# First block's attention: every second step in the order values, turn, scores, with the maximum of these steps behind the copy

## The chip, the cores and the metric

One Trainium2 chip, one core. The time is device microseconds of one execution, the median of the runs. In the text PE is TensorE, DVE is VectorE, ACT is ScalarE and POOL is GpSimd; SP issues the weight transfers.

## What is computed

Two transformer blocks of two layers each, 256 tokens, model width 1024, all in float32. Only the attention of the first block is touched. Each of its layers has three kinds of heads that end in the same softmax over keys and values:

```python
s = concatenate([q @ k.T, q @ k_ctx.T]) * scale        # 8 heads
s_win + bias, s_ctx                                     # 4 heads with a window and a bias
p = softmax(s)
w = p[:, :, 0] - lam * p[:, :, 1]                       # 4 heads whose output is a difference of two maps
o = p @ v  (or w @ v)
```

The first layer does it for the 256 tokens (512 keys: tokens and context) and for the 256 context rows (256 keys); the second layer for the tokens alone.

## The kernel before, in words

Every matmul of the projections is done as three (high and low parts of both sides), and PE runs them back to back almost everywhere. The engines run their own instruction streams in order and meet through semaphores; the orders are written out by hand.

The attention (`pair_attention`, one version for each engine) goes in steps. A step is 128 query rows of two heads. The first layer has 40 steps, the second 20. Two pairs of heads are of the difference kind and come first: each query tile takes two steps there, one for each map. The other six pairs take one step for each query tile. In the first layer a pair of heads has two query tiles of 512 keys and two of 256 keys (the context rows), in this order, so its steps run 512, 512, 256, 256, and of the difference kind four of 512 and four of 256. In the second layer all steps have 512 keys. The last two pairs add a bias in their steps of 512 keys. A step of 512 keys is called big here, one of 256 keys small.

One step `g` passes through these stations:

- scores (PE, L830): two heads side by side on different rows of the array, into PSUM banks `2*(g%2)` and the next; with a bias, four more matmuls against the identity (L833). It waits for the exponentials of step `g-2`, which free the banks.
- maximum (DVE, L1826): one `tensor_reduce` over both banks.
- exponentials (ACT, L1286): two activations with the row sums, into `probs[g%4]`.
- reciprocal (DVE, L1831), then the scaling of both rows of weights (POOL, L677).
- turn (PE, L844): four or eight transposes into banks 4 and 5. It waits for the scaling and for both copies of step `g-1`.
- copies out of PSUM: the even head by ACT (L1278), the odd head by DVE (L1837), into `probsT[g%2]`. Each waits for the turn and for values of step `g-2`.
- values (PE, L859): eight or sixteen matmuls, the two heads side by side on different columns of the array. It waits for both copies of its own step.

After the last step of a pair, its output is rounded by ACT (L1292) and its rest taken by DVE (L1841). After the last step of a difference pair, ACT copies and squares (L1299, L1300), PE sums (L877), ACT takes a logarithm and an exponential (L1311, L1322), DVE scales (L1846), ACT rounds (L1326) and DVE takes the rest (L1820).

The stations of different steps are interleaved by slots. In slot `i` PE issues scores of step `i`, turn of step `i-3`, values of step `i-4`; ACT issues the copy of step `i-3` and the exponentials of step `i`; DVE issues the maximum of step `i`, the reciprocal of step `i-1` and the copy of step `i-3`; all before the work of pair ends. POOL scales in the order of the steps.

Of the kernel before, what the change touches and what calls it, by code (L numbers as in the profile page):

```python
# [23 lines left out]
ALU = mybir.AluOpType  # L24
ACT = mybir.ActivationFunctionType
AX = mybir.AxisListType
# [122 lines left out]
def build_program(nc, io):  # L149
# [3 lines left out]
    with ctx:  # L153
# [3 lines left out]
        def sb(name, shape, dtype=F32, at=None):  # L157
            size = 4 * int(np.prod(shape[1:]))
            size = -(-size // 32) * 32
            if at is None:  # L160
                at = top[0]
                top[0] += size
            return nc.alloc_sbuf_tensor_at(name, [P] + list(shape[1:]), dtype, offset=base + at)
# [22 lines left out]
        hmax = sb("hmax", [P, 2, 2])  # L186
# [117 lines left out]
        ps = ctx.enter_context(nc.psum_tensor("ps", [P, 8, BANK], F32))  # L304


        def sem(name):
            return ctx.enter_context(nc.semaphore(name))
# [54 lines left out]
        pair_s = sem("pair_s")  # L363
        pair_max = sem("pair_max")
# [97 lines left out]
        for l in range(2):  # L462
            for f in ("ffn1", "mix", "ffn2"):
# [3 lines left out]
                n = norms["pre_" + f, l]  # L467
# [57 lines left out]
        def pair_steps(l):  # L525
            out, tiles = [], 4 if l == 0 else 2
            for idx, p in enumerate(PAIRS):
                maps = 2 if p >= 6 else 1
                for qt in range(tiles):
                    for m in range(maps):  # L530
                        out.append(PairStep(l, len(out), idx, qt, m, qt == tiles - 1 and m == maps - 1))
            assert len(out) == PAIR_STEPS[l]
            return out
# [40 lines left out]
        def head_chunk(l, i):  # L574

            st, j = (S[f"k{l}"], i) if i < 5 else (S[f"q{l}"], i - 5)
            return st, Step(0, j, 8), (st.g0 + j) % 4, head_tiles(l)[i]
# [120 lines left out]
        def _(pe):  # L698
# [123 lines left out]
            def pair_attention(l):  # L822
                def scores(st):

                    if st.g >= 2:
                        pe.wait_ge(pair_exp, st.g - 1)
                    b = 2 * (st.g % 2)
                    for qi, ki in ((0, 0), (0, 1), (1, 0)):
                        for c in range(2):
                            last = pe.matmul(ps[:, b + c, 0:st.nk], st.q[c][qi], st.k[c][ki], start=not (qi or ki), stop=qi == 1)  # L830
                    if st.bias:
                        for c in range(2):
                            last = pe.matmul(ps[:, b + c, 0:TX], ident[:], st.bias[c], start=False, stop=True,  # L833
                                             skip_group_check=True)
                    last.then_inc(pair_s, 1)

                def turn(st):
                    pe.wait_ge(pair_scaled, st.g + 1)
                    if st.g >= 1:
                        pe.wait_ge(even_copied, st.g)  # L840
                        pe.wait_ge(odd_copied, st.g)
                    for c in range(2):
                        for k0 in range(0, st.nk, P):
                            last = pe.transpose(ps[:, 4 + c, k0:k0 + P], probs[:, st.g % 4, c, k0:k0 + P], ident[:])  # L844
                    last.then_inc(pair_pt, 1)

                def values(st):

                    pe.wait_ge(even_copied, st.g + 1)
                    pe.wait_ge(odd_copied, st.g + 1)  # L850
                    if l == 0 and st.g == 0:
                        pe.wait_ge(mod_ready, 2)
                    if st.first and st.idx in (2, 3):
                        pe.wait_ge(diff_ln, 2 * l + st.idx - 1)
                    if st.first and st.idx >= 4:
                        pe.wait_ge(pair_l, 6 * l + st.idx - 3)
                    for kt in range(st.nk // P):
                        for c in range(2):
                            last = pe.matmul(ps[64 * c:64 * c + 64, st.bank, st.qt * P:(st.qt + 1) * P],  # L859
                                             v_tok[:, st.k0 // P + kt, st.v[c]:st.v[c] + 64],  # L860
                                             probsT[:, st.g % 2, c, kt * P:(kt + 1) * P],
                                             start=st.opens and kt == 0, stop=st.closes and kt == st.nk // P - 1)
                    last.then_inc(pair_pv, 1)

                run = pair_steps(l)
                n, tq = len(run), T1 if l == 0 else TX
                for i in range(n + 7):
                    if i < n:
                        scores(run[i])
                    if 3 <= i < n + 3:  # L870
                        turn(run[i - 3])
                    if 4 <= i < n + 4:
                        values(run[i - 4])
                    if 6 <= i < n + 6 and run[i - 6].last and run[i - 6].diff:
                        st = run[i - 6]
                        pe.wait_ge(diff_sq, 2 * l + st.idx + 1)
                        pe.matmul(ps[:, st.bank, 0:tq], blocks[:, 0, :], rtmp[:, 0].rearrange("p a t -> p (a t)")[:, 0:tq],  # L877
                                  start=True, stop=True).then_inc(diff_ms, 1)
# [13 lines left out]
            for l in range(2):  # L892

                tq = T1 if l == 0 else TX
                n = norms["n1", l]
# [85 lines left out]
                pe.wait_ge(swap_ready, l + 1)  # L981
                pe.wait_ge(bias_ready, l + 1)
                pair_attention(l)
                pe.wait_ge(pair_l, 6 * (l + 1))
                pe.wait_ge(diff_l, 2 * (l + 1))
# [3 lines left out]
                n = norms["n2", l]  # L989
# [672 lines left out]
        def _(dve):  # L1662
# [148 lines left out]
            def pair_attention(l):  # L1811
                tq = T1 if l == 0 else TX
                crs = rtmp[:, 1].rearrange("p a t -> p (a t)")[:, 0:tq]
                run = pair_steps(l)
                n = len(run)
                for i in range(n + 7):
                    if 9 <= i and i - 9 < n and run[i - 9].last and run[i - 9].diff:
                        st = run[i - 9]
                        dve.wait_ge(diff_h, 2 * l + st.idx + 1)
                        dve.tensor_tensor(hL[:, st.p, 0:tq], csum[:, 0:tq], hH[:, st.p, 0:tq].bitcast(F32),  # L1820
                                          ALU.subtract).then_inc(diff_l, 1)
                    if i < n:
                        st = run[i]
                        dve.wait_ge(pair_s, st.g + 1)
                        b = 2 * (st.g % 2)
                        dve.tensor_reduce(hmax[:, st.g % 2, :], ps[:, b:b + 2, 0:st.nk], AX.X, ALU.max,  # L1826
                                          negate=True).then_inc(pair_max, 1)
                    if 1 <= i < n + 1:
                        st = run[i - 1]
                        dve.wait_ge(pair_exp, st.g + 1)  # L1830
                        dve.reciprocal(hinv[:, st.g % 4, :], hsum[:, st.g % 4, :]).then_inc(pair_inv, 1)  # L1831
                    if 3 <= i < n + 3:
                        st = run[i - 3]
                        dve.wait_ge(pair_pt, st.g + 1)
                        if st.g >= 2:
                            dve.wait_ge(pair_pv, st.g - 1)
                        dve.tensor_copy(probsT[:, st.g % 2, 1, 0:st.nk], ps[:, 5, 0:st.nk]).then_inc(odd_copied, 1)  # L1837
                    if 5 <= i < n + 5 and run[i - 5].last and not run[i - 5].diff:
                        st = run[i - 5]
                        dve.wait_ge(pair_h, 6 * l + st.idx - 1)  # L1840
                        dve.tensor_tensor(hL[:, st.p, 0:tq], ps[:, st.bank, 0:tq], hH[:, st.p, 0:tq].bitcast(F32),  # L1841
                                          ALU.subtract).then_inc(pair_l, 1)
                    if 8 <= i and i - 8 < n and run[i - 8].last and run[i - 8].diff:
                        st = run[i - 8]
                        dve.wait_ge(diff_rs, 2 * l + st.idx + 1)
                        dve.scalar_tensor_tensor(csum[:, 0:tq], csum[:, 0:tq], qgain[:, l, 6:7], crs, ALU.mult,  # L1846
                                                 ALU.mult).then_inc(diff_n, 1)
# [257 lines left out]
            for l in range(2):  # L2105
# [32 lines left out]
                if l == 0:  # L2138
                    n = norms["n1", 0]
# [34 lines left out]
                for i in range(N_HEADT):  # L2174
                    st, s, _, _ = head_chunk(l, i)
# [18 lines left out]
                st = S[f"v{l}"]  # L2194
# [35 lines left out]
                st = S[f"up{l}"]  # L2230
# [217 lines left out]
```

## Time and profile before

| | us |
|---|---|
| median of 3 runs | 2518.3 |
| lowest and highest run | 2512.63 and 2523.11 |
| the profiled execution | 2513.86 |
| its span | 2511.8 |
| attention of the first layer in it, from the first scores to the last rest | 199.8 to 310.2 |
| attention of the second layer in it | 906.6 to 982.2 |

A row of the timeline gives the start in us from the start of the span, the duration, the engine, the line, the operation with the program's names, and in brackets how long the engine was idle before it and who ended that. Consecutive instructions of one form stand in one row with their count. The ends of matmuls are modelled, so what is read from PE are the starts.

### The profile page before, as it was taken

What the parts mean: (1) busy time and instruction counts of PE and PEld (TensorE: products, weight loads), DVE (VectorE), ACT (ScalarE), POOL (GpSimd) and SP (SyncE); (2) the same over time, 40 slices, a digit from 0 to 9 for tenths busy, and PEclk for the clock granted to TensorE, in tenths of its full rate; (3) what the DMA queues carried; (4) which work ended last, traced back from release to release, by engine and by line L of the source; (5) the groups of instructions that cost most, each with busy time, mean ns of one, the idle gap of its engine ahead of it and who ended that gap; (6) DMA issues with size and microseconds to landing.
All of it is one profiled execution on the core that took longest, in us unless ns stands there. A gap on an engine that the chain in (4) does not pass through costs nothing.

```text
span 2511.8 us, 48144 instructions
## 1 busy us (share of the span) xinstructions
PE 2395.1 (95%) x18201; PEld 2156.3 (86%) x18201; DVE 1459.9 (58%) x2419; ACT 1201.9 (48%) x2062; POOL 132.7 (5%) x228
## 2 busy tenths in 40 slices
PE   6999999999999899999999999999999998999998
PEld 4787667777787778999999988999999997898998
DVE  4445545555434546786565684666556647656664
ACT  3535623333323645655444546554445445555553
POOL 1113300000000022000000000000000000000000
PEclk8999999999999989999999989999999998999999
DMA  7551044555433311455555432546545563344664
GB/s 280 189 177 39 10 126 133 155 159 164 126 92 102 105 35 55 148 179 177 169 180 170 157 101 93 160 135 184 170 148 184 166 179 110 102 150 144 186 191 133
DMA packets 100526, 355.38 MB, mean 141 GB/s; under 512 B 11184, under 2 KB 12880, under 8 KB 100400
## 3 DMA queue, kind: packets, MB, share of 16 engines
q1 hardware_dynamic: 86704, 304.45, 38.9%
q0 software_dynamic: 13696, 49.19, 6.1%
q8 instruction: 86, 1.41, 0.2%
q14 instruction: 40, 0.33, 0.0%
HBM read 352.55 MB, written 1.05 MB: 141 GB/s over the span
## 4 chain that ended last, share of the span: by engine, by line
PE 81%; DVE 8%; ACT 5%; issue 4%; DMA 1%; DVEq 1%; ACTq 0%; SPq 0%; POOL 0%
PE ps L701 21%; PE ps L703 20%; PE ps L702 20%; DVE wl L1678 3%; PE ps L718 2%; PE ps L844 2%; PE ps L719 2%; PE ps L722 2%; PE ps L859 2%; PE ps L763 2%; PE ps L830 2%; ACT wh L1225 2%; DMA ada_raw<-in_w_ada 1%; DVE conv L2251 1%; PE ps L769 1%
## 5 line engine op out<-in xcount | busy, mean ns | idle before, releaser
L1678 DVE TENSOR_TENSOR wl<-raw,wh 128x1024 fp32r<-128x1024 f32 x574 | 701.2, 1223 | 559.5 <-ACT wh L1225 556.0
L701 PE MATMUL ps<-hH,wh 128*128 128x272 f32 (+2 forms) x2864 | 892.8, 312 | 9.5 <-DVE hL L1841 3.3
L702 PE MATMUL ps<-hL,wh 128*128 128x272 f32 (+2 forms) x2864 | 873.3, 305 | 0.0
L703 PE MATMUL ps<-hH,wl 128*128 128x272 f32 (+2 forms) x2864 | 872.3, 305 | 0.0
L1225 ACT ACTIVATE wh<-raw 128x1024 fp32r<-128x1024 f32 x574 | 602.1, 1052 | 346.9 <-PE ps L703 320.8
L701 PEld LDWEIGHTS ps<-hH,wh 128*128 128x128 f32 x2864 | 545.2, 190 | 46.2 <-issue 14.0
L703 PEld LDWEIGHTS ps<-hH,wl 128*128 128x128 f32 x2864 | 544.9, 190 | 20.7
L702 PEld LDWEIGHTS ps<-hL,wh 128*128 128x128 f32 x2864 | 545.6, 190 | 19.4 <-issue 0.8
L701 PE MATMUL ps<-actH,wh 128*128 128x272 f32 (+2 forms) x1136 | 343.9, 303 | 3.0 <-DVE wl L1678 2.0
L703 PE MATMUL ps<-actH,wl 128*128 128x272 f32 (+2 forms) x1136 | 345.6, 304 | 0.0
L702 PE MATMUL ps<-actL,wh 128*128 128x272 f32 (+2 forms) x1136 | 343.6, 302 | 0.0
L701 PEld LDWEIGHTS ps<-actH,wh 128*128 128x128 f32 x1136 | 215.1, 189 | 11.8 <-DVE wl L1678 2.5
L702 PEld LDWEIGHTS ps<-actL,wh 128*128 128x128 f32 x1136 | 214.4, 189 | 8.5
L703 PEld LDWEIGHTS ps<-actH,wl 128*128 128x128 f32 x1136 | 214.2, 189 | 7.6
L1343 ACT ACTIVATE silu<-silu 128x272 f32<-128x272 f32 (+1 forms) x88 | 37.7, 428 | 202.4 <-DVE silu L2301 202.3
L1582 ACT ACTIVATE conv<-ps,cols 128x512 f32<-128x512 f32 (+1 forms) x88 | 58.3, 663 | 154.7 <-PE ps L703 146.0
L2251 DVE SCALAR_TENSOR_TENSOR conv<-ps,cols,conv 128x510 f32<-128x510 f32 (+1 forms) x88 | 53.9, 612 | 119.8 <-ACT conv L1582 119.8
L718 PE MATMUL ps<-hH,wh 128*128 128x272 f32 (+2 forms) x240 | 81.7, 354 | 25.5 <-ACT hH L1255 13.4
L1826 DVE TENSOR_REDUCE hmax<-ps 128x2 f32<-128x1024 f32 (+1 forms) x60 | 62.5, 1045 | 44.3 <-PE ps L830 37.6
L719 PE MATMUL ps<-hH,wl 128*128 128x272 f32 (+2 forms) x240 | 80.5, 349 | 0.0
L718 PEld LDWEIGHTS ps<-hH,wh 128*128 128x128 f32 x240 | 52.1, 217 | 32.9 <-issue 28.9
L1286 ACT ACTIVATE probs<-ps,hmax 128x512 f32<-128x512 f32 (+1 forms) x120 | 72.8, 617 | 14.4 <-DVE hmax L1826 14.4
(294 smaller groups left out, 2911.1 us busy)
## 6 DMA issues: line engine op xcount, KB each, us to landing
raw<-in_w_ffn_gu SPq DMA_DIRECT2D x176, 512.0 KB, 3.5
raw<-in_w_mix SPq DMA_DIRECT2D x98, 512.0 KB, 3.5
raw<-in_w_up SPq DMA_DIRECT2D x88, 512.0 KB, 3.6
raw<-in_w_ffn_down SPq DMA_DIRECT2D x64, 512.0 KB, 3.5
ada_next<-in_w_ada POOLq DMA_DIRECT2D x48, 512.0 KB, 3.9
ada_raw<-in_w_ada POOLq DMA_DIRECT2D x32, 512.0 KB, 4.5
raw<-in_w_out SPq DMA_DIRECT2D x32, 512.0 KB, 3.5
raw<-in_w_down SPq DMA_DIRECT2D x32, 512.0 KB, 3.6
```

Of the source, the lines that this page charges most:

```text
L701: pe.matmul(out, a_h, b_h, start=start, stop=False)
L702: pe.matmul(out, a_h, b_l, start=False, stop=False)
L703: return pe.matmul(out, a_l, b_h, start=False, stop=stop)
L718: pe.matmul(ps[:, bank, lo:T], w_h, src[0][:, k, lo:T], start=k == 0, stop=False)
L719: pe.matmul(ps[:, bank, lo:T], w_l, src[0][:, k, lo:T], start=False, stop=False)
L722: last = pe.matmul(ps[:, bank, lo:T], tile_w(slot, k)[0], src[1][:, k, lo:T], start=False, stop=k == KT - 1)
L1225: act.activation(wh[:, slot, :], raw[:, slot, :], ACT.Copy).then_inc(h_split, 1)
L1286: last = act.activation(probs[:, st.g % 4, c, 0:st.nk], ps[:, 2 * (st.g % 2) + c, 0:st.nk], ACT.Exp, bias=hmax[:, st.g % 2, c:c + 1], accu ...
L1582: act.activation(conv[:, r, part, 0:tq], ps[:, bank, 0:tq], ACT.Identity, bias=cols[:, bass.ds(pair + b, 1)], scale=cols[:, bass.ds(pair + ...
L1678: dve.tensor_tensor(wl[:, slot, :], raw[:, slot, :], wh[:, slot, :].bitcast(F32), ALU.subtract).then_inc(l_split, 1)
L1826: dve.tensor_reduce(hmax[:, st.g % 2, :], ps[:, b:b + 2, 0:st.nk], AX.X, ALU.max, negate=True).then_inc(pair_max, 1)
L2251: dve.scalar_tensor_tensor(y[:, :, 1:TX], v[:, :, 0:TX - 1], cols[:, bass.ds(pair + w0, 1)], y[:, :, 1:TX], ALU.mult, ALU.add).then_inc(co ...
```

## The change

In odd slots PE issues values of step `i-4` first, then turn of step `i-3`, then scores of step `i`. In even slots the order stays. DVE issues the maximum of an odd step after the reciprocal of step `i-1` and the copy of step `i-3`, no longer ahead of them. The lists of ACT and POOL stay, and so do all waits and all buffers; there are as many instructions of each kind as before.

```diff
                 for i in range(n + 7):
-                    if i < n:
+                    if i < n and i % 2 == 0:
                         scores(run[i])
+                    if i % 2 and 4 <= i < n + 4:
+                        values(run[i - 4])
                     if 3 <= i < n + 3:
                         turn(run[i - 3])
-                    if 4 <= i < n + 4:
+                    if i % 2 == 0 and 4 <= i < n + 4:
                         values(run[i - 4])
+                    if i < n and i % 2:
+                        scores(run[i])
...
+                def largest(st):
+                    dve.wait_ge(pair_s, st.g + 1)
+                    b = 2 * (st.g % 2)
+                    dve.tensor_reduce(hmax[:, st.g % 2, :], ps[:, b:b + 2, 0:st.nk], AX.X, ALU.max,
+                                      negate=True).then_inc(pair_max, 1)
...
-                    if i < n:
-                        st = run[i]
-                        dve.wait_ge(pair_s, st.g + 1)
-                        b = 2 * (st.g % 2)
-                        dve.tensor_reduce(hmax[:, st.g % 2, :], ps[:, b:b + 2, 0:st.nk], AX.X, ALU.max,
-                                          negate=True).then_inc(pair_max, 1)
+                    if i < n and i % 2 == 0:
+                        largest(run[i])
                     if 1 <= i < n + 1:
...
                         dve.tensor_copy(probsT[:, st.g % 2, 1, 0:st.nk], ps[:, 5, 0:st.nk]).then_inc(odd_copied, 1)
+                    if i < n and i % 2:
+                        largest(run[i])
```

## Rows read from the trace of the kernel before

**Rows 1.** The page's chain that ended last, shares of the span by engine.

```profile
PE 81%; DVE 8%; ACT 5%; issue 4%; DMA 1%; DVEq 1%; ACTq 0%; SPq 0%; POOL 0%
```

**Rows 2.** Windows: stretch, length, each engine's busy us, PEclk, DMA share, GB/s.

```profile
199.80:310.20 110.40, 102.80 (x981) 75.26 (x981) 68.82 (x133) 73.53 (x217) 47.93 (x81) 0.95 0.04 11
906.60:982.20 75.60, 70.59 (x620) 52.47 (x620) 42.73 (x70) 45.19 (x118) 28.98 (x41) 0.87 0.03 9
```

**Rows 3.** PE's waits in the first layer's attention: total us, times, longest.

```profile
PE ps L844 <- DVE probsT L1837: 3.2, 4, 1.4
PE ps L830 <- ACT probs L1286: 2.8, 1, 2.8
```

**Rows 4.** Timeline of PE: one big step, then the next scores.

```profile
942.00 0.49 PE L830 MATMUL ps<-qkH 64*128 64x512 f32 x1
...
942.89 1.09 PE L844 MATMUL ps<-ident,probs 128*128 128x128 f32 x8
943.91 1.09 PE L859 MATMUL ps<-probsT,v_tok 128*64 128x128 f32 x16
...
944.94 0.50 PE L830 MATMUL ps<-qkH 64*128 64x512 f32 x1
```

**Rows 5.** Timeline of PE: one small step.

```profile
299.04 0.39 PE L830 MATMUL ps<-qkH 64*128 64x256 f32 x2
...
299.59 0.66 PE L844 MATMUL ps<-ident,probs 128*128 128x128 f32 x4
300.18 0.66 PE L859 MATMUL ps<-probsT,v_tok 128*64 128x128 f32 x8
```

**Rows 6.** Timeline of DVE: maximum, reciprocal and copy of both sizes.

```profile
223.59 1.23 DVE L1826 TENSOR_REDUCE hmax<-ps 128x2 f32<-128x1024 f32 x1 [0.45 <-PE ps L830]
...
224.80 0.40 DVE L1837 COPY probsT<-ps 128x256 f32<-128x256 f32 x1
...
299.70 0.69 DVE L1826 TENSOR_REDUCE hmax<-ps 128x2 f32<-128x512 f32 x1 [0.32 <-PE ps L830]
...
968.31 1.22 DVE L1826 TENSOR_REDUCE hmax<-ps 128x2 f32<-128x1024 f32 x1 [1.97 <-PE ps L833]
...
973.30 0.15 DVE L1831 RECIPROCAL hinv<-hsum 128x2 f32<-128x2 f32 x1
973.37 0.67 DVE L1837 COPY probsT<-ps 128x512 f32<-128x512 f32 x1
```

**Rows 7.** Timeline of ACT: first and last instruction of two steps' exponentials.

```profile
224.85 0.69 ACT L1286 ACTIVATE probs<-ps,hmax 128x512 f32<-128x512 f32 x1 [0.30 <-DVE hmax L1826]
...
226.09 0.20 ACT L1286 ACTIVATION_READ_ACCUMULATOR probs<-ps,hmax 128x1 f32 x1
...
300.62 0.48 ACT L1286 ACTIVATE probs<-ps,hmax 128x256 f32<-128x256 f32 x1
...
301.43 0.22 ACT L1286 ACTIVATION_READ_ACCUMULATOR probs<-ps,hmax 128x1 f32 x1
```

**Rows 8.** Timeline of PE: a turn that waited for DVE's copy.

```profile
974.19 1.06 PE L844 MATMUL ps<-ident,probs 128*128 128x128 f32 x8 [0.17 <-DVE probsT L1837]
```

**Rows 9.** Timeline of PE's weight loads: a turn straight behind values.

```profile
305.31 0.42 PEld L844 LDWEIGHTS ps<-ident,probs 128*128 128x128 f32 x4 [0.17 <-POOL probs L677]
```

**Rows 10.** Timeline of PE: scores of two steps with a bias.

```profile
966.25 0.49 PE L830 MATMUL ps<-qkH 64*128 64x512 f32 x2
...
970.10 0.50 PE L830 MATMUL ps<-qkH 64*128 64x512 f32 x2
```

**Rows 11.** Groups by line in the first layer's attention: busy us, mean ns.

```profile
L1311 ACT ACTIVATE rtmp<-ps,eps_col 128x512 f32<-128x512 f32 x2 | 1.4, 682 | 0.0
```

**Rows 12.** Timeline of PE: the longest stall between warm steps.

```profile
267.17 0.63 PE L844 MATMUL ps<-ident,probs 128*128 128x128 f32 x4 [1.36 <-DVE probsT L1837]
```

**Rows 13.** Windows again: the granted clock near the attention's start and around this stall.

```profile
204.00:208.00 4.00, 4.00 (x19) 2.75 (x18) 2.52 (x3) 2.31 (x8) 2.52 (x4) 0.50 0.00 0
...
264.00:268.00 4.00, 2.64 (x34) 1.97 (x33) 2.81 (x5) 2.38 (x8) 1.21 (x2) 1.00 0.00 0
```

## The prediction

> **What bounds the kernel now.** I read the page's chain first: PE holds 81% of the span and no other engine comes near [rows 1]. Then the windows of the two attention stretches, the only code that is touched: PE is busy 102.8 of 110.4 us and 70.6 of 75.6 us, while DVE and ACT stand between 57% and 67% [rows 2]. Then PE's waits in the first of them: 3.2 us behind DVE's copies in four places, and one wait of 2.8 us while the pipeline fills [rows 3]. So PE goes through its list almost without waiting, and DVE and ACT have slack. The reader is to see two things in the timeline of PE. A big step is scores 0.89 us, turn 1.02, values 1.03, together 2.94 [rows 4]; a small one 0.55, 0.59 and, values being as long as the turn, 0.59, together 1.73 [rows 5]. And at every change of group about 0.17 us goes by in which no weights are loaded: the row shows it for a turn behind values, with no stall besides [rows 9].
>
> Both attention stretches have the projection matmuls of the next stage right behind them, which need the last output. What is added or saved here comes out at the end, one for one.
>
> **The change on PE.** The work stays, the order changes. Two slots were S T V, S T V with six changes of group; they become V T S, S T V with four, since values meet values and scores meet scores. If 0.17 us goes with each [rows 9], that is 0.34 us in two steps, and 29 such seams in 60 steps make 10 us. This is a credit only where PE's list is what takes longest. In the new order two changes are left of a kind that the list did not have: turn to scores, and values to turn. The second has a row, 0.17 [rows 9]. The first has none: not under 0, not over 0.34 (two such gaps, out of one form and into the other). I take 0.17, the nearest row; each end is 5 us away over 29 seams.
>
> **The change on the dependency chain.** Take an odd step o. PE's list runs: scores o, scores o+1, turn o-2, values o-3, values o-2, turn o-1, scores o+2. DVE's list runs: maximum o, maximum o+1, reciprocal o, copy o-2, reciprocal o+1, copy o-1, maximum o+2. Values o-2 need copy o-2. On DVE that copy is queued behind reciprocal o, which waits for the exponentials of o, which wait for maximum o, which waits for scores o. So the whole softmax of step o now stands between scores o and values o-2, and all PE can issue meanwhile is scores o, scores o+1, turn o-2 and values o-3. Before, the same copy was needed first by turn o-1, with two whole steps and one more scores in between: 2 x 2.94 + 0.89 = 6.77 us for big steps.
>
> Its length for a big step: scores to maximum 1.00 (scores take 0.89 to the next group, and the maximum starts 0.11 after that, 299.59 to 299.70) [rows 4 to 6]; maximum 1.23; handing over 0.03 (224.82 to 224.85); exponentials 1.44 (224.85 to 226.29); handing over 0.03 again; reciprocal to copy 0.07; copy 0.67; copy to PE 0.15 (974.04 to 974.19) [rows 6 to 8]. Sum 4.62, or 4.35 when the copy is a small one (0.40) [rows 6]. A small step: 0.66 + 0.69 + 0.03 + 1.03 + 0.03 + 0.07 + 0.67 + 0.15 = 3.33 [rows 5 to 8]. Before, 6.77 against 4.62 left 2.1 us of slack. After, PE's filling is 0.72 + 0.72 + 1.02 + 0.86 = 3.3 us (scores and values without a change of group 0.17 shorter): PE stalls 1.3 us at values o-2.
>
> From scores o to scores o+2 is then the chain plus values o-2 and turn o-1, against two steps of the old list:
> - Second layer, big steps: 4.62 + 1.02 + 1.02 = 6.66 against 5.88, +0.78.
> - First layer, the six ordinary pairs (big, big, small, small). Odd big step: copy and values of a small one, 4.35 + 0.59 + 1.02 = 5.96. Odd small step: the maximum of the next, big step holds DVE longer than the small step's exponentials: its scores end 0.38 + 1.00 after the start, DVE reaches the copy 1.21 later (223.59 to 224.80) [rows 6], so 2.59 + 0.67 + 0.15 = 3.41, and 3.41 + 1.02 + 0.59 = 5.02. Together 10.98 against 2 x 2.94 + 2 x 1.73 = 9.34, +1.64.
> - A difference pair (four big, four small): 5.96 + 6.66 + (3.33 + 1.02 + 0.59) + (2.59 + 0.40 + 0.15 + 0.59 + 0.59) = 21.9 against 18.7, +3.2.
> - Pairs with a bias: scores to maximum 2.06 (966.25 to 968.31), a step 3.85 (966.25 to 970.10) [rows 6, 10]. First layer: odd big 4.35 + 1.06 + 1.61 = 7.02, odd small 0.38 + 2.06 + 1.21 + 0.82 + 1.61 = 6.08; 13.1 against 9.34 + 2 x 0.91 = 11.16, +1.9. Second layer: 7.72 against 7.70, nothing.
>
> Not all of them count. Each stretch starts at the lower clock: a mean of 0.95 over 110.4 us and 0.87 over 75.6 us [rows 2] is 11 and 20 us at 1.2 GHz instead of 2.4, and the window at 204 shows 0.50 [rows 13]. There PE's part is twice as long and covers the chain. I count half of the first difference pair and five of the eight big pairs of steps in the second layer.
>
> **The sum.** First layer: 4 x 1.64 = 6.6, second difference pair 3.2, half of the first 1.6, two bias pairs 3.8: 15.2. Of the 3.2 us that turns waited for copies [rows 3] about 2 go, since the turn o-1 now comes late anyway: 13.2. Second layer: 5 x 0.78 = 3.9. Then the ends of the four difference pairs. ACT does five operations there of at most 0.68 us in the first layer [rows 11], half as wide in the second, and DVE waits in its list for some of them. Slack hid them; now the exponentials behind them are on the chain. Their price is between nothing and all of it, 2 x 3.4 + 2 x 1.9 = 10.6 us; I take 6, the upper half, because ACT's list and DVE's both pass through them. Together 23 us. POOL's scaling keeps its order and has half its time free [rows 2]; no transfer is moved, since SP's and POOL's lists stay.
>
> The profiled execution took 2513.9 us, so it would become 2537; the median shown is 4.4 us longer, so the forecast is 2518.3 + 23 = 2541 us.
>
> **The rivals.**
> 1. *The saved changes of group show in full.* If the chain fitted under PE's filling, the 10 us come off: 2508 us. For it speaks that each group starts 0.17 us late today [rows 9]. Against it: 4.62 us of chain would have to fit into 3.3. It decides at a chain of 3.3 us, which not one of the measured parts allows. The page "TensorEngine Tiling (Array Packing)" of the Trainium skill, section "Key Properties", says that changing the tiling mode drains TensorE; by that rule every change of group costs, and four instead of six give this rival's 2508 us. The trace agrees that there is a gap; it does not make the gap the bound.
> 2. *The stalls are half as long* (DVE finds the exponentials earlier than I have them, the turn to scores is free, ends of pairs cost nothing): 8 to 12 us, 2528 us.
> 3. *The clock falls within the attention.* In an ordinary pair of the first layer the odd big step's stall is 4.35 - (0.72 + 0.38 + 0.59 + 0.42) = 2.2 us long. In the trace of before 1.36 us of waiting left the clock at 1.00 [rows 12, 13], and behind 2.8 us of waiting it was 0.50 [rows 3, 13]; 2.2 lies between. At 1.2 GHz such a pair takes 2 x 9.34 = 18.7 us instead of 11. If a third of the six pairs ran so, +15: 2556 us; if all, 2587. Of the Trainium skill, "TensorE: Matmul & The Clock Gate", section "A second HAM failure mode: psum-queue depth-cycling", says that short idle times between groups of matmuls, often enough, make the clock go to and fro. That is this rival.
>
> That the change does not do what it says can be left out: the lists are written by hand and in order.
>
> **How the numbers follow.** The forecast has 0.70, rival 1 0.07, rival 2 0.10, rival 3 0.13. Within the forecast the unknown switch is worth 5 us either way, the ends of pairs -6 and +5, the start at the lower clock some 4, so 2530 to 2552. The range takes in rival 2 in part and most of rival 3: 2528 to 2560. About 0.5% (12.6 us, from 2506 to 2531) is what a measurement of this kernel can tell from no change. Slower than that: the forecast almost whole and rival 3, and a small part of rival 2, 0.84. Faster: the lower part of rival 1, 0.03. Same: the rest, 0.13.
>
> **What would show it.** Right: in the trace of after PE's values stand with a wait of 1 to 2 us on DVE's copy (or ACT's) in every second slot, some 25 us in all where before there are none; scores of odd and even steps follow each other without a gap; odd big steps are 6.6 us apart in the second layer where 5.88 was; DVE's reciprocal waits for the exponentials before the copy. The stretches become about 127 and 82 us long, and all stages behind them keep their lengths. Wrong: if values follow values without a wait, the chain is shorter than I have it (rivals 1 and 2); if PEclk is 0.5 in windows from 216 to 300, it is rival 3. The term I trust least is the 6 us for the ends of the difference pairs.

## The result and the profile after

The changed kernel takes 2545.7 us (median; 2538.9 to 2551.6) where the kernel before takes 2515.6 in the same comparison (2512.6 to 2523.1): a ratio of 1.0115 with an interval of 1.0089 to 1.014, some 30 us longer. The forecast was 2541.

Two windows hold most of it. They are the two attention stretches of after, from the first scores to the last rest; the columns are those of [rows 2].

```profile
205.71:337.58 131.87, 107.60 (x981) 79.94 (x980) 69.49 (x133) 74.20 (x217) 47.45 (x81) 0.88 0.03 9
934.28:1014.43 80.15, 64.31 (x620) 48.72 (x620) 43.64 (x70) 45.43 (x118) 28.72 (x41) 0.96 0.03 9
```

Against [rows 2] the first stretch is 21.5 us longer and the second 4.6: 26.1 together. In the second profile of the same kernel, taken later (called the repeat below), they are 131.4 and 80.8, so 26.2. This is the change. The spans of the profiled executions differ by more, 2549.8 against 2511.8. Of the rest, 5.9 us stand ahead of the first scores, which start at 199.8 in the trace of before and anywhere from 201 to 208 in the other kernels' traces, although nothing ahead of them differs; and 5.7 us stand behind the second attention (1535.3 against 1529.6; the repeat has 1531.3). The stretch between the two attentions is 596.4 us before and 596.7 after.

Length less PE's busy time tells more. In the first layer PE is not busy for 24.3 us where it was 7.6, and its busy time grew by 4.8. In the second it is not busy for 15.8 us where it was 5.0, but its busy time fell by 6.3, so only 4.6 of the 10.8 us show.

Where the idle time stands is told by the groups by line over the whole span (busy us, mean ns of one, idle time just before, and what ended it):

```profile
L859 PE MATMUL ps<-probsT,v_tok 128*64 128x128 f32 x800 | 58.8, 288 | 30.4 <-DVE probsT L1844 28.9 <-ACT rtmp L1315 1.2
L844 PE MATMUL ps<-ident,probs 128*128 128x128 f32 x400 | 62.2, 299 | 2.0 <-DVE probsT L1844 2.0
L1290 ACT ACTIVATE probs<-ps,hmax 128x512 f32<-128x512 f32 (+1 forms) x120 | 73.0, 617 | 55.2 <-DVE hmax L1824 55.2
```

Values wait 28.9 us for DVE's copy (L1844 is the copy, L1837 before), where [rows 3] have no such wait. PE's waits of the two stretches one after the other (total us, times, longest):

```profile
PE ps L859 <- DVE probsT L1844: 19.0, 15, 2.6
PE ps L830 <- ACT probs L1290: 2.8, 1, 2.8
PE ps L844 <- DVE probsT L1844: 1.1, 3, 0.6
...
PE ps L859 <- DVE probsT L1844: 10.0, 7, 2.7
```

So 22 stalls, and what turns waited in [rows 3] is down from 3.2 to 1.1 us. The page's chain, where [rows 1] had 81% on PE and 8% on DVE (the repeat has 80% and 8%, so the shares alone settle little):

```profile
PE 79%; DVE 9%; ACT 5%; issue 4%; DMA 2%; DVEq 1%; ACTq 0%; SPq 0%
```

One cycle of the second layer shows the mechanism. The timeline of PE, answering [rows 4]; its first row holds the scores of two steps, the odd one and the next:

```profile
948.99 0.51 PE L830 MATMUL ps<-qkH 32*128 32x512 f32 x4
...
949.93 1.06 PE L844 MATMUL ps<-ident,probs 128*128 128x128 f32 x8
950.93 1.09 PE L859 MATMUL ps<-probsT,v_tok 128*64 128x128 f32 x16
953.66 1.09 PE L859 MATMUL ps<-probsT,v_tok 128*64 128x128 f32 x16 [1.64 <-DVE probsT L1844]
954.69 1.09 PE L844 MATMUL ps<-ident,probs 128*128 128x128 f32 x8
955.71 0.50 PE L830 MATMUL ps<-qkH 32*128 32x512 f32 x2
...
956.61 0.50 PE L830 MATMUL ps<-qkH 64*128 64x512 f32 x1
...
960.37 1.09 PE L859 MATMUL ps<-probsT,v_tok 128*64 128x128 f32 x16 [0.75 <-DVE probsT L1844]
```

The timeline of DVE in the same stretch, answering [rows 6]:

```profile
950.00 2.35 DVE L1824 TENSOR_REDUCE hmax<-ps 128x2 f32<-128x1024 f32 x2 [0.22 <-PE ps L830]
952.75 0.17 DVE L1838 RECIPROCAL hinv<-hsum 128x2 f32<-128x2 f32 x1 [0.39 <-ACT probs L1290]
952.83 0.69 DVE L1844 COPY probsT<-ps 128x512 f32<-128x512 f32 x1
```

And that of ACT, answering [rows 7]:

```profile
951.26 0.69 ACT L1290 ACTIVATE probs<-ps,hmax 128x512 f32<-128x512 f32 x1 [1.57 <-DVE hmax L1824]
...
952.51 0.20 ACT L1290 ACTIVATION_READ_ACCUMULATOR probs<-ps,hmax 128x1 f32 x1
```

Follow it by the starts: scores 948.99, maximum 950.00, exponentials 951.26 to 952.71, reciprocal 952.75, copy 952.83, values 953.66. The turn that the copy reads was done two microseconds earlier; the copy stands behind a reciprocal that waits for exponentials of a later step. The chain is 4.67 us, and from one stalled group of values to the next 953.66 to 960.37, 6.71.

### The profile page after: what moved, and what is told of

Read it like the earlier page. It is cut to its first block, busy times and chain, and to the rows that moved or that the text cites. A ratio compares the mean times of both kernels' runs of the same rounds, so it can differ in the third digit from the quotient of the medians.

```text
span 2549.8 us, 48144 instructions
## 1 busy us (share of the span) xinstructions
PE 2398.3 (94%) x18201; PEld 2162.2 (85%) x18201; DVE 1462.1 (57%) x2419; ACT 1203.8 (47%) x2062; POOL 131.9 (5%) x228
## 4 chain that ended last, share of the span: by engine, by line
PE 79%; DVE 9%; ACT 5%; issue 4%; DMA 2%; DVEq 1%; ACTq 0%; SPq 0%
PE ps L701 21%; PE ps L702 20%; PE ps L703 20%; DVE wl L1682 3%; PE ps L718 2%; PE ps L719 2%; PE ps L722 2%; PE ps L844 2%; PE ps L763 2%; ACT wh L1229 2%; DMA ada_raw<-in_w_ada 2%; PE ps L859 1%; PE ps L830 1%; DVE conv L2260 1%; DVE hmax L1824 1%
## 5 line engine op out<-in xcount | busy, mean ns | idle before, releaser
L701 PEld LDWEIGHTS ps<-hH,wh 128*128 128x128 f32 x2864 | 545.0, 190 | 46.4 <-issue 13.8
L859 PE MATMUL ps<-probsT,v_tok 128*64 128x128 f32 x800 | 58.8, 288 | 30.4 <-DVE probsT L1844 28.9
L859 PEld LDWEIGHTS ps<-probsT,v_tok 128*64 128x64 f32 x800 | 45.4, 141 | 41.5 <-ACT probsT L1282 23.9
```

The costliest lines, as they stand in the source:

```text
L701: pe.matmul(out, a_h, b_h, start=start, stop=False)
```

## Experiments

Three theories stood first. A: the softmax of the odd step, from its scores to DVE's copy behind it, now lies between scores and values and is longer than what PE can issue meanwhile. B: the loss is the clock, which falls in the stalls. C: the later maximum on DVE is what costs. Lengths of the attention stretches are read as above, from the first scores to the last rest; the ratio to the kernel before, with its interval, is from timed runs.

| kernel | ratio | first layer, us | second layer, us |
|---|---|---|---|
| before | 1 | 110.4 | 75.6 |
| after | 1.0115 (1.0089 to 1.014) | 131.9 | 80.2 |
| after, the repeat | 1.0105 (1.0086 to 1.0125) | 131.4 | 80.8 |
| PE's order only | 1.0141 (1.0123 to 1.0159) | 135.2 | 84.6 |
| maximum only | 1.0052 (1.0035 to 1.0068) | 117.6 | 76.3 |
| first layer only | 1.0069 (1.0052 to 1.0086) | 130.5 | 74.7 |
| second layer only | 1.0032 (1.0022 to 1.0042) | 111.0 | 80.8 |
| before, longer maximum | 1.0016 (1.0001 to 1.0031) | 115.9 | 76.1 |
| after, longer maximum | 1.0178 (1.0157 to 1.0198) | 139.8 | 89.3 |
| after, copies ahead | 1.0030 (1.0017 to 1.0042) | 117.8 | 75.6 |
| after, rest behind | 1.0090 (1.0077 to 1.0103) | 127.6 | 78.5 |
| before, rest behind | 0.9985 (0.9971 to 0.9999) | 107.8 | 75.6 |
| copies ahead, rest behind | 1.0026 (1.0012 to 1.0039) | 115.7 | 73.6 |

**The repeat.** The kernel after, unchanged.

> The changed kernel once more, as the yardstick of this group. Theory A (the softmax of an odd step stands in front of the next values, so PE stalls there for 1 to 2 us): 25 to 32 us over the kernel before, PE's waits for the copies near 29 us, attention stretches near 130 and 80 us. Theory B (most of the first layer's loss is the clock falling inside the stalls): the first stretch varies with the number of falls, 5 us or more between this profile and the last one.

The 26 us in the stretches came again, 27 in the medians (2544.2 against 2516.8). The clock falls in four places of the first stretch here as well, so this run does not tell A from B.

**PE's order alone.** The PE part of the diff on the kernel before; DVE keeps `if i < n:` with every maximum first in its slot.

> PE's new order alone; the maximum of odd steps stands ahead of the reciprocal and the copy again. Theory A: the chain from scores to the next values stays and the copy of step i-3 comes behind the late maximum as well, so it is no better than the whole change: 30 to 38 us over before. Theory C (it is the maximum's move that costs, since it delays the exponentials): within 10 us of before.

It is 36 us slower than before, more than the whole change. C falls: the later maximum does not cost anything in company, it gives back some 8 us of stretch. With the old list, DVE reaches the copy of an odd slot only behind the maximum of scores that PE now issues last in that slot, and the waits go to the turns as well. PE's waits in its first attention:

```profile
PE ps L844 <- DVE probsT L1841: 19.9, 17, 2.1
PE ps L859 <- DVE probsT L1841: 7.8, 12, 2.5
```

**The maximum alone.** The DVE part of the diff (`largest` for odd steps behind the copy) on the kernel before.

> The maximum of odd steps behind the copy, PE's order as before. Theory A: PE has two whole steps between the scores and the turn that needs the copy, so little of it shows: about 10 us over before (the copy now waits for the turn ahead of the maximum, and the maximum for nothing else). Theory C: 25 us or more over before.

It is 8.0 us longer in the stretches and 13 by the ratio; the other 5 us were not found in a place that the change touches. Scores wait for exponentials that come later, 9.0 us in nine places where [rows 3] have one wait of 2.8:

```profile
PE ps L830 <- ACT probs L1286: 9.0, 9, 2.8
```

So each half of the change loses by itself, and the two do not add up: 8 and 34 us of stretch apart, 26 together.

**One layer at a time.** `l == 0` or `l == 1` added to the conditions of the change.

> The whole change in the first layer alone. Theory A: 16 to 22 us over before, and with the second layer alone the two add up to the whole change within 5 us. Theory B: the first stretch is as long as the falls of the clock make it; with none inside, 126 us, with four, 132.

> The whole change in the second layer alone (20 steps, all big); the first layer in the old order. Theory A: 4 to 9 us over before, the second stretch near 80 us where 75.6 was, the first at 110. Theory B: no fall of the clock in this stretch (the stalls are shorter, 1.3 us), so the same 4 to 9 us; if the loss were the clock's alone, nothing.

0.69% and 0.32% make the 1.0 to 1.15% of the whole, and in each trace only the layer with the new order is longer. The second layer's old order stands at 74.7 us behind a first layer with the new one, so neither is paid in the other.

**Is it the chain?** Half a reduction more ahead of the maximum of odd steps, in both orders:

```
+ if st.g % 2:
+     dve.tensor_reduce(hinv[:, st.g % 4, :], ps[:, b:b + 2, 0:st.nk // 2], AX.X, ALU.max)
  dve.tensor_reduce(hmax[:, st.g % 2, :], ps[:, b:b + 2, 0:st.nk], AX.X, ALU.max,
                    negate=True).then_inc(pair_max, 1)
```

> The kernel before with one more reduction over half of the keys (0.6 us for a big step) in front of the maximum of odd steps; its result is overwritten. It makes the chain from scores to copy 0.6 us longer. Theory A: the old order has 2 us of slack there, so 0.2 us of each 0.6 at most shows, 2 to 7 us over before. If the chain bound the old order too: 15 us.

> The same extra reduction in the changed kernel. Theory A: the chain is what PE waits for, so nearly all of it shows: 10 to 15 us over the changed kernel, 40 us over before. If the changed kernel loses by changes of group or by the clock and not by the chain: 2 to 7 us over the changed kernel, as in the old order.

In the old order it costs 0.16% (6 us of stretch), in the new 0.73% on top of after by the ratios, and 8.4 and 8.5 us of stretch, each against the repeat. That is A's direction, and a little more than the 10 to 15 us that it said. In the second layer the cycle is 7.30 us (stalled values at 961.92 and 969.22) where 6.71 was: most of the added reduction (one of that width takes 0.69 us, [rows 6]) goes into each cycle, as on a chain without slack.

**Shorten the chain, keep PE's order.** DVE's copy ahead of its reciprocal in all slots, and ACT's exponentials of an odd step behind the copy of the next slot:

```
  ACT:  - if i < n: exps(run[i])
        + if i % 2 == 0 and 1 <= i < n + 1: exps(run[i - 1])
        + if i < n and i % 2 == 0: exps(run[i])
  DVE:  the block with the copy moved ahead of the block with the reciprocal
```

> The changed kernel with the chain cut: DVE copies ahead of the reciprocal, and ACT does the exponentials of an odd step behind the copy of the next slot, so that values o-2 no longer stand behind the exponentials of step o. Theory A: 8 to 14 us below the changed kernel, 15 to 20 over before; what is left is the maximum of two steps ahead of the copy. If the loss lies elsewhere (PE's order as such): as the changed kernel.

PE's order is that of after, and 18.6 of its 26.1 us of stretch are gone, more than was expected. PE's waits at values in its first attention, 19.0 us in after:

```profile
PE ps L859 <- DVE probsT L1842: 10.4, 10, 2.3
```

The four falls of the clock are gone as well (below). That shows A: most of what PE lost, it lost to where the copies and the exponentials stand in the lists of DVE and ACT, and not to its own order. A shorter chain still binds: the cycle of the second layer is 6.15 us (values at 934.59 and 940.74), between 6.71 and the 5.88 of the old order. The two moves were made together; what each does alone, and what both do in the old order, was not tried.

**The ends of the difference pairs.** The longest stalls of after follow one pattern. The timeline of DVE in after, around the first of them:

```profile
250.32 0.74 DVE L1855 SCALAR_TENSOR_TENSOR csum<-csum,qgain,rtmp 128x512 f32<-128x512 f32 x1
252.01 0.69 DVE L1831 TENSOR_TENSOR hL<-csum,hH 128x512 fp32r<-128x512 f32 x1 [0.95 <-ACT hH L1330]
252.62 1.22 DVE L1824 TENSOR_REDUCE hmax<-ps 128x2 f32<-128x1024 f32 x1
253.76 0.15 DVE L1838 RECIPROCAL hinv<-hsum 128x2 f32<-128x2 f32 x1
253.83 0.40 DVE L1844 COPY probsT<-ps 128x256 f32<-128x256 f32 x1
```

And the values on PE that wait for this copy:

```profile
254.38 1.12 PE L859 MATMUL ps<-probsT,v_tok 128*64 128x128 f32 x8 [2.64 <-DVE probsT L1844]
```

The rest of the pair (L1831) waits for ACT's rounding, and a maximum whose scores have long been issued (249.60), a reciprocal and the copy stand behind it. Moving that block behind the copy of its slot, in three kernels, tests whether it is paid there (D) or whether ACT's operations set these stalls (E).

> The kernel after, with VectorE's rest of a difference pair moved from ahead of the even maximum of its slot to behind the copy of the same slot; everything else as in the kernel after. In the kernel after, this rest waits for ScalarE's rounding while the scores of the maximum behind it are long done (scores 249.60 to 250.49, maximum at 252.62; scores 969.94, maximum at 973.53), and the longest stalls of TensorE at values, 2.64, 2.27 and 2.71 us, follow. Theory D (the ends of the difference pairs are paid on the chain, in four places, mainly through this rest): about 2 us in each of four places comes back, 6 to 8 us in all, and the two stalls of 2.64 and 2.27 us in the first layer shrink below 1.5 us. If the two falls of the clock at 252 and 280 hang on those stalls, they go as well and it is 8 to 10 us. Theory E (ScalarE's five operations at the ends set these stalls, not the order on VectorE): less than 2 us comes back. Time by D about 2536 us where the kernel after has 2544, by E 2542 or more.

> The kernel before with the same move of the rest of a difference pair behind the copy of its slot. In the old order the maximum has two steps of slack, so by theory D the move is worth nothing here: within 1 us of the kernel before. If it is worth several us here too, the price of the ends was there before the change and is not a part of what the change cost.

> The kernel in which VectorE's copy stands ahead of its reciprocal and ScalarE's exponentials of an odd step behind its next copy, with the rest of a difference pair moved as in the other two. That kernel kept 14.3 us of waits at values (10.4 in the first layer, the longest 2.3; 3.9 in the second) and its attention was 117.8 and 75.6 us. By theory D some 4 to 6 us of them go: 113 to 115 and 73 to 74 us, some 2522 to 2524 us in all, still no faster than the kernel before. By theory E it stays at 2527 us.

The same place in the timeline of DVE, in the kernel after with the rest behind:

```profile
251.62 1.22 DVE L1824 TENSOR_REDUCE hmax<-ps 128x2 f32<-128x1024 f32 x1
252.75 0.16 DVE L1833 RECIPROCAL hinv<-hsum 128x2 f32<-128x2 f32 x1
252.82 0.41 DVE L1839 COPY probsT<-ps 128x256 f32<-128x256 f32 x1
253.14 0.68 DVE L1843 TENSOR_TENSOR hL<-csum,hH 128x512 fp32r<-128x512 f32 x1
```

And its values on PE:

```profile
253.38 0.66 PE L859 MATMUL ps<-probsT,v_tok 128*64 128x128 f32 x8 [1.00 <-DVE probsT L1839]
```

The stall is 1.00 us where it was 2.64, and the one behind the second difference pair 0.63 where it was 2.27. The pair of heads in which the first stands (scores of one odd small step to those four steps later) takes 249.69 to 260.57, 10.88 us, where after has 249.04 to 263.17, 14.13. Little of that is the stalls: the pair's next one is 1.90 us where it was 0.76, so both together are 0.5 us shorter. The rest goes with a fall of the clock that after has there (252 to 260, below) and this kernel has not.

The second layer has no fall near its ends and is plainer. Its longest stall in after:

```profile
975.55 1.09 PE L859 MATMUL ps<-probsT,v_tok 128*64 128x128 f32 x16 [2.71 <-DVE probsT L1844]
```

And the same with the rest behind:

```profile
971.22 1.09 PE L859 MATMUL ps<-probsT,v_tok 128*64 128x128 f32 x16 [0.96 <-DVE probsT L1839]
```

From odd scores to the next odd scores, the two cycles that hold the ends take 8.46 and 8.48 us in after (from 969.14 and 985.23) and 6.72 and 6.86 with the rest behind (from 966.54 and 980.89), while the old order has 5.9 and 6.8 with and without the move. So D names the cause of these stalls.

Its size was missed. The stretches together are 5.9 us shorter than in after, where 6 to 8 were expected, but the time is 2541.5 us, near what E expected, and in the old order, where D expected nothing, 2.6 us come off the first layer too. One of the two falls of the clock that were to go stays (0.70 in the window at 280), and another comes near the end of the second layer. By the ratios it is 0.15% in both orders (1.0105 to 1.0090, with intervals that overlap, and 0.9985). What the change itself adds at these ends is therefore between nothing, by the ratios, and 3.4 us, by the stretches, or some 5 us if the price of that late fall, 1.6 us (below), is taken off them; the last is an estimate.

The kernel before with the rest behind is 0.15% faster than the kernel before (0.01 to 0.29%), the only one here on that side; that is under what the prediction called measurable, and stands on its own trace, in which the turns' waits of [rows 3] are 1.6 us instead of 3.2. With copies ahead the move takes 4.1 us off the stretches, as D expected, and brings the ratio from 1.0030 to 1.0026, still no faster than before.

**B, the clock.** The windows of after that show the falls of the granted clock between the start of the first attention and its end (columns of [rows 2]):

```profile
252.00:256.00 4.00, 1.62 (x11) 1.32 (x12) 2.38 (x5) 1.70 (x5) 1.47 (x3) 0.72 0.00 0
256.00:260.00 4.00, 4.00 (x21) 2.82 (x21) 2.25 (x3) 0.96 (x2) 0.98 (x2) 0.50 0.00 0
...
280.00:284.00 4.00, 4.00 (x33) 2.98 (x31) 1.79 (x4) 1.37 (x4) 1.48 (x3) 0.64 0.02 4
...
296.00:300.00 4.00, 2.19 (x15) 1.90 (x16) 0.91 (x4) 2.31 (x9) 2.27 (x4) 0.77 0.02 6
...
324.00:328.00 4.00, 2.42 (x15) 2.12 (x16) 0.68 (x4) 2.08 (x9) 2.27 (x4) 0.68 0.00 0
```

In the trace of before no window between 216 and 308 us is below 1.00. So B is true as a fact: four falls to 1.2 GHz (0.50), each over within some 3 to 7 us. Its price can be read where two traces have the same code and one has no fall. In the last pair of heads after falls; the kernel with the first layer only does not:

```profile
320.00:324.00 4.00, 3.34 (x28) 2.05 (x24) 2.19 (x4) 1.17 (x4) 1.36 (x2) 1.00 0.00 2
324.00:328.00 4.00, 2.63 (x26) 2.15 (x27) 1.90 (x5) 2.15 (x8) 2.28 (x4) 1.00 0.00 0
```

The pair's odd small steps have their scores at 314.07 and 328.53 in after, 14.46 us (the repeat: 14.39), and at 313.54 and 326.66, 13.12 us, without the fall. A fall costs 1.3 us there. A second place is the end of the second layer, where the kernel with the rest behind has a fall and after has none:

```profile
1000.00:1004.00 4.00, 2.43 (x20) 2.13 (x21) 1.19 (x3) 1.38 (x4) 2.25 (x3) 0.73 0.06 9
```

From the last odd scores to the last rest it takes 14.21 us (995.83 to 1010.04), after with the same instructions 12.63 (1001.80 to 1014.43; the repeat 12.61): 1.6 us. If each of the four falls in the first layer of after cost as much, they would be 5 to 6 us, and more if the first, which lasts longer, costs more; that is an estimate.

With the copies ahead there is no such fall, with PE's order unchanged; in the old order with the longer maximum, whose turns wait up to 2.0 us, there is one (0.61 in the window at 280). The kernel with PE's order only has falls in two places (0.66 in the window at 244, 0.79 and 0.78 in those at 260 and 264), and yet its first stretch is 3.3 us longer than that of after with four. So the falls come with stalls and add to them, but they do not set how much is lost.

## Why the prediction came out right

**The chain.** It forecast 4.62 us from scores to values and a cycle of 6.66 in the second layer; 4.67 and 6.71 were measured. Each part has its predicted place, the reciprocal waiting for the exponentials ahead of the copy among them. The one pair of heads in the first layer of after with neither a fall of the clock nor an end of a difference pair shows the same: 11.02 us (odd small steps' scores at 263.17 and 274.19) where 10.98 was worked out, and with a bias the 13.12 above where it was 13.1. One cycle was worked out wrongly: with a bias in the second layer it is 8.09 us from scores to scores (993.71 to 1001.80) where 7.72 was forecast, as in the old order (962.38 to 970.10). The exponentials that the reciprocal needs are done at 998.47, but the maximum of the next step, whose scores and bias PE issues in between, stands ahead of it in DVE's list:

```profile
997.72 1.23 DVE L1824 TENSOR_REDUCE hmax<-ps 128x2 f32<-128x1024 f32 x1 [0.73 <-PE ps L833]
998.86 0.15 DVE L1838 RECIPROCAL hinv<-hsum 128x2 f32<-128x2 f32 x1
```

**The filling.** A stall of 1.3 us was forecast; it is 1.64 and then 0.75. PE's filling swings (3.0 and 3.9 us), the cycle does not. The stall is what is left over, and the cycle is the number to trust.

**The credit.** Rival 1 does not hold: 10 us from fewer changes of group do not show. What can be read of the changes: scores of two ordinary steps in a row take 1.58 us to the next turn (969.14 to 970.72) where twice 0.89 was; so a seam there is worth 0.20, near the 0.17 of [rows 9]. Two values in a row, 1.97 us in the kernel with PE's order only (960.50 to 962.47), against twice 1.02: 0.07. The switch from turn to scores, which no row of the kernel before had, is now seen in PE's weight loads, with the 0.17 us that was taken:

```profile
955.71 0.18 PEld L830 LDWEIGHTS ps<-qkH 32*128 32x128 f32 x2 [0.17 <-issue]
```

The Trainium skill ("TensorEngine Tiling (Array Packing)", "Key Properties") says that each change of the tiling mode drains TensorE. The trace agrees that there is a price, 0.07 to 0.20 us at these seams; but what is saved there on PE ends as waiting.

**The sum.** First layer: 13.2 and a share of the ends' 6 us, some 17, was forecast; 21.5 came. Second layer: 6; 4.6 to 5.2 came. The difference pairs of the first layer, up to the last of their scores, went from 38.25 to 43.33 us, +5.1 where 1.6 and 3.2 stood in the sum. The six other pairs went from 62.70 to 79.49, +16.8, where four times 1.64 and two times 1.9 make 10.4. **This is the term that was too small.** In it are the four falls, estimated at 5 to 6 us, which stood under rival 3 and not in the sum, and the ends, which stood there with 6 us for both layers where the runs allow 0 to some 5. The 2 us for the turns' waits were right, 3.2 to 1.1.

That the second layer's total came out is in part luck. Three of its cycles take 6.71 us where 6.66 was forecast; the two with the ends take 1.6 to 1.7 us more than they do with the rest behind, and the one with a bias 0.4 more than forecast. PE's idle time grew by 10.8 us in all, and its busy time fell by 6.3, which nothing in the sum foresaw ([rows 2] have a mean clock of 0.87 there, after 0.96). The time itself was missed by 5 us, what was added by 7 (23 forecast, 30 by the medians): the sum was added to a median of 2518.3, and the comparison has 2515.6 for the kernel before. Some 4 us of the 30 are not in the two stretches, and no run shows where they are.

**The rivals.** Rival 3 had the right mechanism and the wrong price. It let PE's whole pair run at half speed, 18.7 us instead of 11; what was measured is 1.3 and 1.6 us for a fall. PE was not waiting while the clock was low (busy for all of the windows at 256 and 280 above); the clock was back within a few microseconds. The Trainium skill ("TensorE: Matmul & The Clock Gate", "A second HAM failure mode: psum-queue depth-cycling") says that short idle times between groups of matmuls, often enough, make the clock go to and fro. The trace agrees: four falls in a stretch of 132 us, beside stalls of 1.7 to 2.6 us. Rival 2 would need stalls of half the size; 29 us of waits at values speak against it, where the forecast had some 25.

**Signs.** Waits at values in every second slot: in 22 of the 30 odd steps, 29 us in all. Stretches of 127 and 82 us: 131.9 and 80.2. The stages behind keep their lengths: 596.4 and 596.7 between the attentions; behind the second 1529.6 before, 1535.3 after and 1531.3 in the repeat, so a few microseconds there go with the run. PEclk of 0.50 from 216 to 300, named as the sign of rival 3: seen, in part.

## What to carry to other kernels

Before two stages change places on one engine, follow each wait of the new list through the other engines' lists: an instruction that is ready (here a copy) may stand behind one that waits for a later step, and then the whole of that step is on the path. Price a reordering by its cycle, from one stage to the same stage two steps on, as the longest of the engines' lists and the chain; the stall is only the remainder. Work that waits for another engine (here the rest at the end of a pair) belongs behind the instructions that others are waiting for.

## What the runs showed of the hardware

**When the clock falls.** The length of a stall alone does not tell. In after the granted clock fell from 2.4 to 1.2 GHz around stalls of 2.64 us (254.38), 2.27 (279.82), 1.91 (297.81) and 1.70 (325.58), and stayed at 1.00 around one of 2.24 at 234.98, one of 1.70 at 312.46 and one of 2.71 at 975.55. The stall of 1.70 us in the last pair is there with the fall in after and without it in the kernel with the first layer only (325.05), between the same instructions. What tells them apart is open; no run was made for it.

**Scores side by side.** Two steps of a difference pair, scores of 32 rows each, take 0.94 us together (948.99 to 949.93), and one of them alone 0.90 (955.71 to 956.61). The new order puts them next to each other, which I had not counted. The Trainium skill ("TensorE: Matmul & The Clock Gate", "Why this matters for your kernels") says that matmuls in different groups of 32 rows run at the same time; the trace agrees. It did not help: the cycle is 6.72 us with such a pair (948.99 to 955.71) and 6.71 without (955.71 to 962.42).

**An earlier warm clock.** In the second layer the start at the lower clock was shorter in the new order: a mean granted clock of 0.92 to 0.96 over the stretch with PE's order of after and no other additions (after, its repeat, PE's order only, second layer only), against 0.87 to 0.91 in four kernels with the old one (before, before with the rest behind, first layer only, maximum only). Among these eight PE's busy time fell with it, from 68.0 to 70.6 us to 64.3 to 66.9. The five other kernels have 0.89 to 0.93 with either order, some with falls later in the stretch. How much of that is the clock, how much the scores side by side and how much the seams was not taken apart.
